# One block for load, projection and compression in the recent path of a hybrid attention trunk

**Profile.** The page is one execution under the profiler, slowest core; times in us unless marked ns, Lnnn a source line. Parts: engine busy times, 40 slices in busy tenths (PEclk is TensorE's granted clock), DMA queues, the critical chain, the costliest instruction groups (busy, mean ns, idle before and its releaser), DMA issues. The chain is left out here.

```text
span 1111.6 us, 15052 instructions; the slowest of 8 cores (1099.5 to 1111.6 us)
## 1 busy us (share of the span) xinstructions
PE 958.3 (86%) x5692; PEld 857.7 (77%) x5692; DVE 643.3 (58%) x1007; ACT 539.3 (49%) x901; POOL 162.3 (15%) x222
## 2 busy tenths in 40 slices
PE   3699999598598989898668999999977999569996
PEld 2578889466487979797668999999977999447775
DVE  3722124432698988987445454454445777467885
ACT  6511012432568777876353433333354445257775
POOL 0000000111657575742000000000000000000000
PEclk9799999788699999999788999999996999779998
DMA  5211113430000000000323555455433333099992
GB/s 152 77 57 40 55 55 99 114 104 1 1 1 8 1 8 1 2 1 2 114 79 111 146 158 141 145 153 150 137 100 104 111 111 103 30 338 310 333 330 100
DMA packets 32576, 113.48 MB, mean 102 GB/s; under 512 B 5476, under 2 KB 6024, under 8 KB 31728
## 3 DMA queue, kind: packets, MB, share of 16 engines
q1 hardware_dynamic: 31424, 110.74, 32.1%
q0 software_dynamic: 1072, 1.69, 0.6%
HBM read 111.89 MB, written 0.52 MB: 101 GB/s over the span
## 5 line engine op out<-in xcount | busy, mean ns | idle before, releaser
L144 PE MATMUL PS<-XH,WHI 128*128 128x320 f32 (+2 forms) x872 | 278.6, 337 | 40.3 <-DVE XL L234 23.3
L144 PE MATMUL PS<-XL,WHI 128*128 128x320 f32 (+2 forms) x872 | 274.4, 333 | 0.0
L144 PE MATMUL PS<-XH,WLO 128*128 128x320 f32 (+2 forms) x872 | 274.2, 332 | 0.0
L326 ACT CAST WHI<-W 128x1024 fp32r<-128x1024 f32 (+2 forms) x121 | 124.4, 1028 | 193.5 <-PE PS L144 176.7
L144 PEld LDWEIGHTS PS<-XH,WHI 128*128 128x128 f32 x872 | 169.5, 195 | 54.2 <-DVE XL L234 24.3
L331 DVE TENSOR_TENSOR WLO<-W,WHI 128x1024 fp32r<-128x1024 f32 (+2 forms) x121 | 145.4, 1201 | 83.7 <-ACT WHI L326 83.1
L144 PEld LDWEIGHTS PS<-XL,WHI 128*128 128x128 f32 x872 | 169.6, 194 | 8.6
L144 PEld LDWEIGHTS PS<-XH,WLO 128*128 128x128 f32 x872 | 169.3, 194 | 8.6
L2369 DVE TENSOR_TENSOR rppr<-PS,rppr 128x384 fp32r<-128x384 f32 (+2 forms) x160 | 84.5, 558 | 15.7 <-ACT rppr L2169 15.0
L3032 DVE TENSOR_TENSOR tail_wlo<-tail_ring,tail_whi 128x1024 fp32r<-128x1024 f32 x74 | 87.1, 1222 | 9.6 <-ACT tail_whi L2996 8.0
L2169 ACT CAST rppr<-PS 128x384 fp32r<-128x384 f32 (+2 forms) x160 | 74.5, 485 | 37.1 <-PE PS L2499 35.1
(11 more groups left out here) (236 smaller groups left out, 1592.8 us busy)
## 6 DMA issues: line engine op xcount, KB each, us to landing
tail_ring<-tail_w SPq DMA_DIRECT2D x74, 512.0 KB, 9.3
W<-w SPq DMA_DIRECT2D x60, 512.0 KB, 3.8
W<-sb_in SPq DMA_DIRECT2D x24, 512.0 KB, 3.8
W<-nsa_in SPq DMA_DIRECT2D x20, 512.0 KB, 3.5
H<-x SPq DMA_DIRECT2D x4, 1024.0 KB, 11.8
cw1r<-cmp_w SPq DMA_DIRECT2D x2, 2048.0 KB, 14.9
W<-nsa_out SPq DMA_DIRECT2D x8, 512.0 KB, 3.9
W<-w SPq DMA_DIRECT2D x8, 384.0 KB, 3.2
```

The costliest lines, as they stand in the source:

```text
L144: last = nc.tensor.matmul(out[:, span.psum(part)], w[:, k, :], x[:, k, part], start=(k == 0 and w is whi and x is xh), stop=(k == n - 1 an ...
L326: self.nc.scalar.copy(self.m.WHI[:, slot, 0:n, 0:cols], self.m.W32[:, slot, 0:n, 0:cols]).then_inc(self.high, 1)
```

**Timings so far.**

| | us |
|---|---|
| median of 3 runs (lowest, highest) | 1116.12 (1114.69, 1117.30) |
| profiled execution: its time | 1113.34 |
| profiled execution: span of the slowest core (core 0) | 1111.6 |
| spans of the other cores | 1099.5 to 1107.4 |
| PE busy in the span | 958.3 (86%) |
| DVE busy | 643.3 (58%) |
| ACT busy | 539.3 (49%) |
| POOL busy | 162.3 (15%) |

**Computes.**

```python
def _rmsnorm(x, g):
    y = x * lax.rsqrt(jnp.mean(x * x, axis=-1, keepdims=True) + RMS_EPS)
    return y * g

proj = h @ w_in                          # h = rmsnorm(x), w_in 1024 x (1024 + 6*256 + 48)
q, kc, vc, ksl, vsl, kw, vw, gt = jnp.split(proj, cuts, axis=-1)
gates = jax.nn.sigmoid(gt + gate_b)
kc = _compress(kc, cmp_pe[0], cmp_w1[0], cmp_w2[0])
vc = _compress(vc, cmp_pe[1], cmp_w1[1], cmp_w2[1])

def _compress(kv, pe, w1, w2):           # blocks of 32 tokens, one every 16, per group of heads
    ...
    blk = blk + pe[None, None, :, None, :]
    flat = jnp.moveaxis(blk, 3, 2).reshape(b, nc, g, CMP_BLOCK * dh)
    return jax.nn.gelu(flat @ w1) @ w2
```

**Patch.**

`load_input`, `nsa_projection` and `recent_compress` of the recent path become one block, `recent_front`. (The other path, `own_attention`, keeps the first two; `nsa_projection` only loses its `queries` argument.) What it does:

- PE multiplies strips with x times gain, without 1/rms: XH is made straight from H (ACT copy with the gain as scale), XL is H times gain minus XH (one DVE operation). 1/rms is applied when a strip leaves PSUM, in the drain's multiplication.
- The sum of squares: ACT squares each tile, POOL adds the eight, the total is split once into halves, and PE sums it with four matmuls after the first pair.
- x is loaded in eight transfers of 0.5 MB, gains first, the first two weight strips behind tiles 0 and 1.
- The jobs of PE stand in one list: strips 8 to 11, gates, strips 12 and 13, four compression strips (keys), strips 14 and 15, four compression strips (values), strips 16 to 19, the 8 query strips. A compression strip is loaded and split like any other (512 KB, from the re-ordered input `cmp_strips`) and multiplied as fp32r halves with 258 columns: 4 groups x 64 blocks and two columns of the position term. The second strip of each pair reads the moving operand from its second column on and adds to the same PSUM tile. PSUM has three tiles of two banks in turn, the fourth for sums, transposes and the second layer.
- Side work stands in tables `extras` (number n of the job: steps that an engine does after its part in job n).
- The first group's key halves, the gate copies, and the tables `kext`, `qext` of group 1, `lower` and `fold` move into the attention block. `masks`, `cmask`, `eye`, `forced` and `some` get other places in memory.

The core of the diff:

```diff
+JOBS = ([("strip", n) for n in (8, 9, 10, 11)] + [("gate",)] + [("strip", n) for n in (12, 13)] + COMPRESS_JOBS[0]
+        + [("strip", n) for n in (14, 15)] + COMPRESS_JOBS[1] + [("strip", n) for n in range(16, 20)]
+        + [("strip", n) for n in range(KT)])
+OUTPUTS = [n for n, job in enumerate(JOBS) if job[0] != "comp" or job[3] == 1]
...
+            sp.dma_start(m.gains[:], gains).then_inc(gains_in, 16)
+            for k in range(KT):
+                sp.dma_start(m.H[:, k, :], x[:, k, :]).then_inc(x_in[k], 16)
+                if k < 2:
+                    load(k)
...
+            for n in range(2, N):
+                load(n)
+                if n == 4:
+                    sp.wait_ge(rooted, 2)
+                    sp.dma_start(pe_[:].rearrange("p w a r -> p w (a r)"), cmp_pe).then_inc(small_in, 16)
+                    sp.dma_start(w2[:], cmp_w2).then_inc(small_in, 16)
...
+            for k in range(1, KT):
+                pool.wait_ge(squared, k + 1)
+                before = sq[:, 0, :] if k == 1 else acc[:]
+                nc.gpsimd.tensor_tensor(acc[:], before, sq[:, k % 4, :], ALU.add).then_inc(accumulated, 1)
+                pool.wait_ge(accumulated, k)
...
+            def x_tile(k):
+                act.wait_ge(x_in[k], 16)
+                nc.scalar.activation(m.XH[:, k, :], m.H[:, k, :], ACT.Copy, scale=m.gains[:, 0, k:k + 1]).then_inc(x_high, 1)
+                if k >= 4:
+                    act.wait_ge(accumulated, max(k - 4, 1))
+                nc.scalar.activation(sq[:, k % 4, :], m.H[:, k, :], ACT.Square).then_inc(squared, 1)
...
+            extras = {3: [lambda: x2_high_parts(0, 0)], 4: [lambda: x2_high_parts(0, 1)], 7: [sigmoid],
+                      9: [lambda: gelu(0, 0)], 11: [lambda: gelu(0, 1), lambda: x2_high_parts(1, 0)],
+                      12: [lambda: x2_high_parts(1, 1), keys_high],
+                      15: [lambda: gelu(1, 0)], 17: [lambda: gelu(1, 1)], 18: [comp_values_high],
+                      20: [lambda: values_high(0)], 21: [lambda: values_high(1)], 22: [lambda: values_high(2)],
+                      24: [lambda: values_high(3)], 26: [lambda: queries_high(0)], 27: [lambda: queries_high(1)]}
+            for k in range(KT):
+                x_tile(k)
+                if k < 2:
+                    split(k)
+            act.wait_ge(accumulated, KT - 1)
+            nc.scalar.copy(acc_hi[:], acc[:]).then_inc(acc_high, 1)
+            split(2)
+            root()
+            for n in range(2, N):
+                split(n + 1)
+                for step in extras.get(n, ()):
+                    step()
...
+                dve.wait_ge(x_high, k + 1)
+                nc.vector.scalar_tensor_tensor(out=m.XL[:, k, :], in0=m.H[:, k, :], scalar=m.gains[:, 0, k:k + 1],
+                                               in1=m.XH[:, k, :].bitcast(F32), op0=ALU.mult,
+                                               op1=ALU.subtract).then_inc(x_low, 1)
...
+                else:
+                    nc.vector.tensor_tensor(m.proj[:, job[1], :], psum, rstd[:], ALU.mult).then_inc(st.drained, 1)
...
+            for n in range(2, N):
+                if n == 2:
+                    drain(0)
+                drain(n - 1)
+                split(n + 1)
+                for step in extras.get(n, ()):
+                    step()
+            drain(N - 1)
...
+                    for r in range(KT):
+                        for w, part in ((m.WHI, 0), (m.WHI, 1), (m.WLO, 0)):
+                            last = nc.tensor.matmul(out[:, 0:COMP_COLS], w[:, slot, r, :],
+                                                    x2[part][:, r, first:first + COMP_COLS],
+                                                    start=(not first and not r and w is m.WHI and not part),
+                                                    stop=(first == 1 and r == KT - 1 and w is m.WLO))
...
+            extras = {5: [turn_gates], 11: [second_keys], 17: [second_values], 19: [lambda: turn_values(0)],
+                      20: [lambda: turn_values(1)], 21: [lambda: turn_values(2)], 23: [lambda: turn_values(3)]}
...
 FIRST = {
-    "act": {-1: [("table",), ("comp_exp",)], 4: [("comp_keep", 0)], 5: [("comp_keep", 1)]},
-    "dve": {-1: [("comp_scores",), ("comp_total",)], 1: [("importance",), ("compare", 0), ("compare", 1), ("compare", 2)],
+    "act": {-1: [("table",), ("k_high", 1), ("k_high_again", 1), ("comp_exp",), ("k_high", 0), ("k_high_again", 0)], 4: [("comp_keep", 0)], 5: [("comp_keep", 1)]},
+    "dve": {-1: [("gates",), ("comp_scores",), ("comp_total",)], 1: [("importance",), ("compare", 0), ("compare", 1), ("compare", 2)],
...
-    "pool": {-1: [("comp_probs",), ("comp_adds",)], 1: [("count", 0), ("count", 1), ("count", 2)], 3: [("comp_gate",)]},
+    "pool": {-1: [("k_low", 1, 0), ("k_low", 1, 1), ("comp_probs",), ("comp_adds",), ("k_low", 0, 0), ("k_low", 0, 1)], 1: [("count", 0), ("count", 1), ("count", 2)], 3: [("comp_gate",)]},
```

More of the change, by code:

```diff
@@ L1817, in _, with split @@
         @block.scalar
         def _(act):
[L1819 to L1827 removed]
+            def split(n):
+                if n < N:
+                    st.split_high(act, n, n % 2, n // 2 + 1, cols=width(JOBS[n]))
@@ new lines, in gelu, with sigmoid @@
+            def gelu(which, half):
+                act.wait_ge(st.drained, 2 + OUTPUTS.index(8 + 6 * which + 2 * half) + 1)
+                if which and not half:
+                    act.wait_ge(kready, 1)
+                nc.scalar.activation(gel[:, half, :], hid[:, 0:GROUPS * NCP], ACT.Gelu_apprx_tanh,
+                                     bias=hid[:, GROUPS * NCP:GROUPS * NCP + 1]).then_inc(gelled, 1)
+            def sigmoid():
+                act.wait_ge(biased, 1)
+                nc.scalar.activation(m.gates[:, 4:], m.gates[:, 4:], ACT.Sigmoid).then_inc(gated, 1)
@@ new lines, in _ @@
+            dve.sem_inc(st.low, 2)
+            dve.sem_inc(st.drained, 2)
+            dve.wait_ge(made, 1)
+            nc.vector.tensor_copy(m.ones[:], ones32[:]).then_inc(rounded, 1)
+            dve.wait_ge(gains_in, 16)
+            for k in range(KT):
+                x_tile(k)
+                if k < 2:
+                    split(k)
+            dve.wait_ge(acc_high, 1)
+            nc.vector.tensor_tensor(acc_lo[:], acc[:], acc_hi[:].bitcast(F32), ALU.subtract).then_inc(acc_low, 1)
+            split(2)
@@ new lines, in multiply @@
+            def multiply(n):
+                job = JOBS[n]
+                pe.wait_ge(st.low, n + 3)
+                opens = n == 0 or n - 1 in OUTPUTS
+                o = OUTPUTS.index(job_output(n))
+                if opens and o >= PSUM_SLOTS:
+                    pe.wait_ge(st.drained, 2 + o - PSUM_SLOTS + 1)
+                slot, out = n % 2, out_psum(job_output(n))
+                if job[0] != "comp":
+                    if job[0] == "gate":
+                        last = strip_products(nc, out[0:GC], m.WHI[:, slot, :, 0:GC], m.WLO[:, slot, :, 0:GC], m.XH, m.XL,
+                                              KT, QUAD)
+                    else:
+                        last = strip_products(nc, out, m.WHI[:, slot], m.WLO[:, slot], m.XH, m.XL, KT, columns(job))
+                else:
+                    _, which, half, first = job
+                    if not half and not first:
+                        pe.wait_ge(x2_low, 2 * which + 2)
+                        pe.wait_ge(x2_fixed, 2)
+                    for r in range(KT):
[4 more added lines that the diff above has]
+                                                    stop=(first == 1 and r == KT - 1 and w is m.WLO))
+                last.then_inc(st.multiplied, 1)
@@ new lines, in _ @@
+            pe.wait_ge(rounded, 1)
+            pe.wait_ge(acc_low, 1)
+            pe.wait_ge(made, 4)
+            for part in (acc_hi, acc_lo):
+                for cols in EVERY.parts:
+                    last = nc.tensor.matmul(strip_psum(m, 3)[:, cols], m.ones[:], part[:, cols], start=(part is acc_hi),
+                                            stop=(part is acc_lo))
+            last.then_inc(summed, 1)
+            for n in range(2, N):
+                multiply(n)
+                for step in extras.get(n, ()):
+                    step()
```

490 lines of the change are left out of this document (293 added, 197 removed).

**Forecast.** PE bounds the kernel, so only its waits and its own work before the attention pay. Terms -25.4 - 24.8 - 2.0 = -52.2 take the profiled 1113.3 to 1061.1; the median lies 2.8 above: 1064 us, range 1056 to 1075.

**Effect.** Faster: a run takes 4.4% less time than it did.

| | us |
|---|---|
| median of the changed kernel, 4 runs (lowest, highest) | 1065.15 (1064.61, 1068.11) |
| median of the kernel before, 4 runs beside them | 1115.4 (1111.46, 1117.30) |
| ratio, 95% interval | 0.956 (0.953 to 0.959) |
| forecast, as a ratio to its 1116.12 | 0.953 |
| profiled execution: time, span (slowest core, core 6) | 1065.41, 1063.7 |

What follows compares the result with a forecast made beforehand.

Steps and rivals of the forecast that it cites:

- What bounds the kernel: Whole kernel: PE, busy 86% of 1111.6 us; before the attention it stands still some 46 us, with about 46 made cheaper.
- Part 1, the opening: Load, norm and first pair: third strip starts at 38.0 us instead of 63.4, a gain of 25.4.
- the second strip's low part to 14.9: Opening: PE starts at 10.9 us, then waits until 14.9 for DVE's low part of the second weight strip.
- PE alone sets the end: Opening with DVE undisturbed: second strip's low part done at 14.1 us, PE paces the rest, third strip at 36.9.
- The price of XL: Opening: DVE's XL operation takes 1.28 us alone and 3.4 beside POOL's adds.
- rival 1: Opening: POOL's adds also lengthen, by 1.22 from 2.35 us; third strip at 41.3, +3.3, total 1067; chance 0.12.
- Part 2, the middle: Third strip to attention: 37.4 us replace 62.2 beyond the unchanged 142.6, gaining 24.8; attention starts near 218.0.
- rival 2: Compression products cost 0.121 us or below instead of 0.145: 4.6 to 7 us less, total 1058; chance 0.11.
- Part 3, the attention's first steps: Start of attention: first scores at 2.4 GHz; between 0.5 us lost and 2.8 gained, taken as -2.0.
- 3: Side work (17 us of ACT pair copies, or as much GELU and value copies) comes out of its cover: 1081; chance 0.10.
- 4: Compression: fp32r reads from a row's second element run like plain fp32, 0.453 us per matmul, +59: 1123; chance 0.03.
- 5: Opening gains nothing: strips still wait for 1/rms or pair copies, only the middle's gain comes: 1089; chance 0.02.

**Why the prediction was right in sum and wrong in its parts.**

**What bounds the kernel** held. Waits and cheaper products of the first 268 us gave the gain. From the first selected unit to the end the mean core takes 817.6 us before (mean span 1105.1 less 287.5) and 818.7 after (1057.9 less 239.2): costing the rest at nothing is right within 1.1 us. (From the one slowest core to the other it is 2.7 us more, 819.6 and 822.3.)

**Part 1, the opening: forecast 38.0, measured 42.09 on core 6 and 41.1 on average.** The step that failed is "the second strip's low part to 14.9", and with it the clock behind it. The forecast had "PE alone sets the end" as its other case, with that part at 14.1 and the third strip at 36.9, and this is the case that core 6 shows, only later. The part was ready at 17.46, and PE began it at 17.51: 3.4 us late. Of these 1.9 are the second tile of x, taken up at 11.7 and not at 9.7 (undisturbed, the part would have been ready at 14.77 + 1.23 = 16.0), and 1.5 are POOL's first add, for which the sum had 0.8 (14.1 to 14.9). PE then needed 1.7 more than forecast: the six matmuls of the first strip's second tile ran at 1.2 GHz, where the forecast had PE at 2.4 GHz already, for 1.3, and the pair in which the clock changes (0.92 at 22.80, later ones 0.62) for 0.3. 36.9 + 3.4 + 1.7 = 42.0, and 42.09 was measured. How much of the slow stretch belongs to the wait is open, for it runs from 0 to 7 pairs on cores with like waits. The price of XL came out right (3.4, came 3.35) by a rule that had only DVE pay; POOL's adds were put at 2.35 and took 3.25, near the 3.57 of rival 1. Rival 1 was wrong for core 6 but only just: on four cores PE waited for the total, and with PE out of the way the pair decides, as the run with the early second strip shows.

The misread row is the earlier trace rows: POOL's count lasted 0.77 beside DVE, and the forecast took it that POOL pays nothing. What the row holds is that a pair of operations, DVE 0.42 alone and POOL 0.73, comes round in about 0.86 while both queues are full: it is the common pace that counts, and it is the same rule as at 1024 columns (0.42 + 0.73 - 0.28 = 0.87). The rows of the changed kernel's comparisons show it again, one 0.94 us DVE operation every 0.86. The Trainium skill (SBUF — State Buffer, SBUF: two separate sides) has the port pair that the two share as a lock that one instruction holds from start to end, so that the other stands still; a strict reading of it gives 3.63 for XL and add. The rows agree but for 0.28 us of overlap.

**Part 2, the middle: forecast 180.0, measured 176.47.** Cut at PE's own changes of work on core 6:

| us | forecast | measured |
|---|---|---|
| 10 full strips, 8 query strips, gates | 142.6 | 144.65 |
| compression, with the waits behind it | 27.8 + 0.7 | 25.3 |
| value transposes | 5.4 | 3.2 |
| second layer and gate transposes | 2.6 | 2.45 |
| border | 0.9 | 0.85 |

The compression step failed, and rival 2's price is the true one: 0.12 (92.06, 92.18). The row of four 256-column products was misread. (314.51 - 313.93) / 4 = 0.145 runs from one kind of product to another kind, and includes the change. Durations of groups of the same kind in the kernel before show what one more product costs, two against three of them (PE, core 0):

```profile
301.60 0.48 PE L2560 MATMUL PS<-rppr,rvwr 128*128 128x256 f32 x2
302.06 0.60 PE L2560 MATMUL PS<-rppr,rvwr 128*128 128x256 f32 x3
```

0.12 each, and four at 0.74 are 0.14 more at most. The transposes were priced at 0.17 from a row that stood partly at 1.2 GHz; in the dense block eight take 0.79 (174.61 to 175.40). Against these gains of 5.4 stand 2.05 that the forecast did not have. In nine places PE comes back to strips from other products, and the strip then takes 0.07 to 0.23 more than its 10.88 or 3.52, 1.3 in all; the other 0.8 lie in the first strips and the gates (0.3), in one query strip (0.3) and at the last strip's end. The cover held: the waits are 1.5 on core 6 and 0.5 on average, where the stalls were put at 0.7; one of them, 1.15, is over the 1 us that was to be a sign of error. The price of the low pair copies, 1.03 against about 0.75 assumed, stayed hidden.

The Trainium skill (TensorE: Matmul & The Clock Gate, Back-to-back issue gap) gave an estimate of 0.110 us for such a product; the rows say 0.120, and 0.227 for 512 columns against its 0.216: about 0.01 dearer each in this kernel. The forecast weighed that rule against the wrong row and chose the row.

**Part 3, the attention's first steps: forecast -2.0; core 0 against core 6, -1.0 (23.83 to 22.85); from mean to mean, +1.0 (22.0 to 22.9).** From core 0 to core 6 the fold came 2.2 us sooner (11.9 to 9.7 behind the attention's start), as the forecast had it, and 1.2 were lost behind the fold. But the gain is one of core 0, the slowest and the only one read: on the other seven the scores had begun at 2.4 GHz before (the 20 matmuls take 2.5 to 3.1 us there and 4.8 on core 0). The same first matmul on core 2 of the kernel before:

```profile
263.54 0.38 PE L2428 MATMUL PS<-rcmaskr,reyer 128*128 128x320 f32 x1 [2.01 <-PEq L1774]
```

0.38 us, against 0.60 on core 0. And the second key's halves on POOL, said to lie "ahead of the counts", lay beside DVE's ranking operations; the run with the key half on DVE takes them away, and that is worth 1.2 us between fold and selected unit.

**Rivals.** 1 near but not deciding; 2 right in its price, hidden in the time by the late opening; 3 and 4 fell; 5 fell, since no strip waited for 1/rms or pair copies. In the profiled executions the gain is 47.9 us and not 52.2: +4.1 from the opening, -3.5 from the middle, +1.0 from the attention's first steps and +2.7 from the rest, where the slowest core is not the same one. The medians are 50.3 apart. That the errors of the parts cancel is luck, and the nearness of the sum says little of the steps.

**What to carry to other kernels.**

Where DVE and POOL both have queues of SBUF work, price the pair: one common pace, both durations alone added, less about a quarter of a microsecond (0.23 and 0.28 here); also a tiny DVE operation waits for the whole of POOL's. Take the price of one more product from groups of the same kind that differ in count, never from the distance to the next kind. And moving a normalization behind the product pays by what it takes out of PE's wait; once that is gone, look for the one early operation that holds the second piece of work, since PE's lateness there can also cost it the higher clock (4.1 to 4.5 slow pairs of matmuls on average with the second strip at 17, 2.5 with it at 15.3).

**What was not expected of the hardware.**

A DVE operation with one input, short when alone, suffers beside POOL as well: 0.69 us becomes 2.82. On core 6 the second 0.5 MB load of x landed 5.8 us after the first (5.9 and 11.7), with a weight strip of the same size between them; on the other seven ACT takes it up 3.0 to 4.3 us after the first. An fp32r product that reads from the second element of a row costs the same 0.12 us as one that reads from the first. Core 6 kept a granted clock of 1.00 through 158 us of nearly unbroken products, and on all eight cores third strip to attention took 174.3 to 176.5 us, so none of them fell to 1.2 GHz there.
